# Adaptive modulation in four steps of 256 features with the first projections woven in: a hybrid mLSTM and gMLP layer on eight cores

**Trace summary.** One profiled execution on the slowest core, in us unless ns is written; L12 is line 12 of the kernel. 1 busy time (PEld: TensorE's weight loads), 2 busy tenths in 40 slices (PEclk: granted clock), 3 DMA queues, 4 the chain that ended last, 5 costly groups with the idle time before them and its releaser, 6 DMA issues.

```text
span 883.4 us, 13492 instructions; the slowest of 8 cores (870.7 to 883.4 us)
## 1 busy us (share of the span) xinstructions
PE 835.4 (95%) x5018; PEld 760.1 (86%) x5018; DVE 452.3 (51%) x721; ACT 304.1 (34%) x492; POOL 153.8 (17%) x132
## 2 busy tenths in 40 slices
PE   3749999999999999999999999999999999999995
PEld 1539999999999888888888888888999999988995
DVE  3886877978446222432143224322433566578773
ACT  4445676658445110311121112111326142235330
POOL 1774955773000000000000000000010000000011
PEclk9659888888899999999999999999999999999997
DMA  8857665756465200310031003000576642356751
GB/s 252 242 152 205 182 206 183 211 155 196 142 183 182 82 1 1 96 49 1 1 95 48 1 1 96 25 1 0 148 231 211 206 135 74 121 167 219 210 149 75
DMA packets 32815, 108.91 MB, mean 123 GB/s; under 512 B 3676, under 2 KB 5980, under 8 KB 32112
## 3 DMA queue, kind: packets, MB, share of 16 engines
q1 hardware_dynamic: 21888, 77.15, 30.0%
q0 software_dynamic: 3744, 16.36, 5.2%
q10 hardware_dynamic: 7120, 14.55, 5.2%
HBM read 97.15 MB, written 10.90 MB: 122 GB/s over the span
## 4 chain that ended last, share of the span: by engine, by line
PE 88%; DVE 5%; DMA 3%; issue 2%; ACT 1%; POOL 0%; DVEq 0%; POOLq 0%; ACTq 0%; SPq 0%
PE blk L788 35%; PE blk L828 31%; PE blk L804 8%; PE side L899 5%; DMA wlo_raw<-w_units 3%; PE side L872 2%; PE blk L775 1%; DVE wlo L1101 1%; PE side L939 1%; PE side L937 1%; PE side L997 1%; ACT whi L580 1%; PE side L854 1%; PE side L918 1%; DVE hown_raw L1139 1%
## 5 line engine op out<-in xcount | busy, mean ns | idle before, releaser
L788 PE MATMUL blk<-whi,hrem 128*128 128x512 f32 x896 | 280.6, 389 | 0.0
L1101 DVE TENSOR_TENSOR wlo<-wlo_raw,whi 128x1024 fp32r<-128x1024 f32 x142 | 184.6, 1325 | 84.1 <-ACT whi L580 81.8
L828 PE MATMUL blk<-hown,whi 128*128 128x272 f32 (+1 forms) x1024 | 217.5, 310 | 0.0
L788 PEld LDWEIGHTS blk<-whi,hrem 128*128 128x128 f32 x896 | 168.2, 188 | 34.3
L580 ACT ACTIVATE whi<-wlo_raw 128x1024 fp32r<-128x1024 f32 x144 | 147.5, 1052 | 111.2 <-DMA wlo_raw<-w_units 111.0
L828 PEld LDWEIGHTS blk<-hown,whi 128*128 128x128 f32 x1024 | 179.4, 208 | 0.1
L788 PE MATMUL blk<-wlo,hrem 128*128 128x512 f32 x448 | 174.5, 389 | 0.0
L828 PE MATMUL blk<-hown,wlo 128*128 128x272 f32 (+1 forms) x512 | 160.8, 314 | 10.5 <-DVE hown L1145 10.5
L1186 DVE SCALAR_TENSOR_TENSOR kslot<-blk,ew,kslot 128x256 fp32r<-128x256 f32 x56 | 27.0, 483 | 211.1 <-ACT vslot L623 211.1
L828 PEld LDWEIGHTS blk<-hown,wlo 128*128 128x128 f32 x512 | 106.7, 208 | 10.9 <-issue 10.6
L621 ACT ACTIVATE kslot<-blk,ew 128x256 fp32r<-128x256 f32 x56 | 26.5, 473 | 256.6 <-PE blk L788 233.6
(11 more groups left out here) (254 smaller groups left out, 979.2 us busy)
## 6 DMA issues: line engine op xcount, KB each, us to landing
wlo_raw<-w_units SPq DMA_DIRECT2D x144, 512.0 KB, 4.4
xt<-x_rem ACTq DMA_DIRECT2D x14, 512.0 KB, 4.2
own_d<-stage ACTq DMA_DIRECT2D x20, 272.0 KB, 4.6
run_state<-state POOLq DMA_DIRECT2D x4, 514.0 KB, 5.4
state_d<-run_state POOLq DMA_DIRECT2D x4, 514.0 KB, 4.7
Sh<-state_d POOLq DMA_DIRECT2D x4, 514.0 KB, 5.1
state_out<-Sh POOLq DMA_DIRECT2D x4, 514.0 KB, 6.1
uz<-own_d POOLq DMA_DIRECT2D x1, 1088.0 KB, 14.5
```

The lines of the kernel that those rows point to most:

```text
L788: last = nc.tensor.matmul(b[:, c, :], hrem[l][:, 2 * s.g + c, K, :], wring[r][:, slot_of(n), k * 512:(k + 1) * 512], start=(K == 0 and q = ...
L828: last = nc.tensor.matmul(b[:, f, 0:hi - lo], wring[l][:, slot_of(n), k * DH + f * P:k * DH + (f + 1) * P], src[r][:, K, lo:hi], start=(K ...
L1101: nc.vector.tensor_tensor(wring[1][:, slot_of(n), :], wraw[:, slot_of(n), :], wring[0][:, slot_of(n), :].bitcast(F32), ALU.subtract).then_ ...
```

**Timings so far.**

| What | Value |
|---|---|
| median of 3 runs | 928.62 us (878.13 to 951.78) |
| profiled execution, its own time | 884.93 us |
| its span on the slowest core | 883.4 us |
| TensorE busy | 835.4 us (95%) |
| VectorE, ScalarE, GpSimd busy | 452.3, 304.1, 153.8 us |
| chain that ended last | PE 88%, DVE 5%, DMA 3%, issue 2% |
| DMA over the whole span | 108.91 MB, mean 123 GB/s |

**Task.**

```python
def rmsnorm(x, g):
    return x * lax.rsqrt(jnp.mean(x * x, axis=-1, keepdims=True) + EPS) * g

def layer(x, c, ...):
    mod = silu(c) @ w_ada + b_ada          # (1024) @ (1024 x 3072)
    shift, scale, gate = jnp.split(mod, 3, axis=-1)
    h = rmsnorm(x, norm_g) * (1 + scale) + shift
    q, k, v, o, z_a, g_if, u, v_b, z_b, g_a, g_b = split_cols(h @ w_in)
    ...  # mLSTM scans over chunks of 128 tokens, spatial gating, projections
    return x + gate * (merged @ w_out)
```

**Patch.** The 16 weight units of shift and scale leave the ring for 16 tiles of their own, with a slot each; their high parts have eight slots. Each of four modulation steps now makes shift and scale of the same 256 features. The own tokens are one unit of 272. After each step its feature pair is turned, modulated by VectorE and split. ScalarE and VectorE square and sum the own tokens, which GpSimd did before. The first two q projections take each feature tile as its pair is ready. GpSimd starts the context's tree when the last pair is ready. The later token units come every four thirds of a step, where they came every seven fifths, and spreading a unit's roots moves into the middle of a step.

```diff
+        with ExitStack() as st:
+            mod_raw, mod_lo = raw_and_part(st, "mod_lo", [P, MOD_UNITS, UNIT])
+            mod_hi = sb(st, "mod_hi", [P, MOD_HI, UNIT], F32R)
+            x0 = sb(st, "x0", [P, KT, TOK])
+            rdiag0 = sb(st, "rdiag0", [P, TOK])
+            mod_rows = sb(st, "mod_rows", [4, 2, 512])
+            wif = sb(st, "wif", [P, KT, N_IF])[:, :, :]
         hrem_raw, hrem = zip(*(raw_and_part(early, f"hrem{r}", [P, REM, KT, P]) for r in range(2)))
...
+        def stream(u):
+            return 0 if u == 1 else 1
...
+        def shift_of(k):
+            return 4 * (k // 2) + k % 2
+        SUMS_AT = {s: [] for s in range(len(STEPS))}
+        ROOTS_AT, SCALED_AT, GATES_AT = ({s: [] for s in range(-1, len(STEPS))} for _ in range(3))
+        STEP_OF = [0, 0] + [2 + (u - 2) * 4 // 3 for u in range(2, NU)]
...
-                for n in range(UNITS):
+                def load(n):
                     if n >= RING:
                         sp.wait_ge(w_used, n - RING + 1)
                     sp.dma_start(wraw[:, slot_of(n), :], w_units[n]).then_inc(w_loaded[slot_of(n)], 16)
-                    if n == 1:
+                for m in range(MOD_UNITS):
+                    sp.dma_start(mod_raw[:, m, :], w_mod[m]).then_inc(m_loaded[m], 16)
+                    if m == 1:
                         sp.dma_start(cst[:, 0:N_FIRST], consts[:, 0:N_FIRST]).then_inc(const_loaded, 16)
-                    if n == STEPS[4].units[0]:
+                    if m == 7:
+                        sp.dma_start(wif, w_if).then_inc(wif_loaded, 16)
+                    if m == 11:
+                        load(0)
+                for n in range(1, UNITS):
+                    load(n)
+                    if n == 3:
                         sp.dma_start(cst[:, N_FIRST:], consts[:, N_FIRST:]).then_inc(more_const_loaded, 16)
-                    if n == 2:
-                        sp.dma_start(wif, w_if).then_inc(wif_loaded, 16)
...
+                power(0)
+                pool.wait_ge(pair_ready, PAIRS)
+                pool.wait_ge(wif_split, 1)
+                tree(1)
+                for u in range(1, NU):
+                    early_tree = u <= 2 or STEP_OF[u] - STEP_OF[u - 2] > 2
...
+                def mod_high(m):
+                    act.wait_ge(m_loaded[m], 16)
+                    if m >= MOD_HI:
+                        act.wait_ge(m_used, m - MOD_HI + 1)
+                    nc.scalar.activation(mod_hi[:, m % MOD_HI, :], mod_raw[:, m, :], ACT.Copy).then_inc(m_hi, 1)
...
+                def high_pair(j):
+                    act.wait_ge(pair32, j + 1)
+                    two = slice(2 * j, 2 * j + 2)
+                    nc.scalar.activation(h_unit(0, 0)[:, two, :], h_raw(1, 0)[:, two, :], ACT.Copy).then_inc(pair_hi, 1)
...
+                act.dma_start(x0[:, :, :], x_own).then_inc(x0_loaded, 16)
                 act.wait_ge(c_loaded, 16)
                 nc.scalar.activation(csig[:, :, :], cT[:, :, :], ACT.Sigmoid).then_inc(c_sig, 1)
                 act.wait_ge(c_silu, 1)
                 nc.scalar.activation(few_c[0], csil[:, :, :], ACT.Copy).then_inc(c_hi, 1)
-                load_x(0)
-                for n in STEPS[0].units:
-                    split(n)
+                for m in range(4):
+                    mod_high(m)
+                act.wait_ge(x0_loaded, 16)
+                nc.scalar.activation(h_raw(0, 0), x0[:, :, :], ACT.Square).then_inc(first_sq, 1)
+                for m in range(4, 10):
+                    mod_high(m)
+                high_pair(0)
                 act.wait_ge(wif_loaded, 16)
                 nc.scalar.activation(few_if[0], wif, ACT.Copy).then_inc(wif_hi, 1)
+                for m in range(10, 12):
+                    mod_high(m)
+                high_pair(1)
+                load_x(1)
+                split(0)
+                for m in range(12, 15):
+                    mod_high(m)
+                high_pair(2)
+                mod_high(15)
+                load_x(2)
+                load_x(3)
+                split(1)
+                split(2)
+                high_pair(3)
+                split(3)
...
+                def mod_products(m):
+                    j, uu = m // PER_PAIR, m % PER_PAIR
+                    pe.wait_ge(m_split, m + 1)
+                    if uu == 0 and j >= 2:
+                        pe.wait_ge(rows_taken, j - 1)
+                    for k in range(2):
+                        K = 2 * uu + k
+                        at = C0 + 4 * K
+                        for r in (1, 0):
+                            wt = mod_lo[:, m, :] if r else mod_hi[:, m % MOD_HI, :]
+                            last = nc.tensor.matmul(blk[1][:, j % 2, :], few[:, at:at + P], wt[:, k * 512:(k + 1) * 512],
+                                                    start=(K == 0 and r == 1), stop=(K == KT - 1 and r == 0))
+                    last.then_inc(m_used, 1)
+                def first_products(s, K):
+                    uu, k = K // 4, K % 4
+                    n = s.units[uu]
+                    for f in range(2):
+                        for q, (l, r) in enumerate(PASSES):
+                            last = nc.tensor.matmul(blk[s.p][:, f, 0:TOK], wring[l][:, slot_of(n), k * DH + f * P:k * DH + (f + 1) * P],
+                                                    hown[r][:, K, 0:TOK], start=(K == 0 and q == 0), stop=(K == KT - 1 and q == 2))
+                    return last
+                def block_products(s, between):
...
+                            if uu:
+                                for u in between:
+                                    spread(u)
...
-                        last = nc.tensor.transpose(side[1][:, (4 * j + n) * 4:(4 * j + n + 1) * 4],
-                                                   mod_rows[:, (j % 2) * 512 + n * P:(j % 2) * 512 + (n + 1) * P], ident[0:4, 0:4])
+                        last = nc.tensor.matmul(side[1][:, (4 * j + n) * 2:(4 * j + n + 1) * 2], mod_rows[:, j % 2, n * P:(n + 1) * P],
+                                                sum_parts[0:4, :], start=True, stop=True)
...
+                pe.wait_ge(c_split, 1)
+                for m in range(4):
+                    mod_products(m)
+                pe.wait_ge(const_loaded, 16)
+                sum_squares(0)
+                mod_products(4)
+                mod_products(5)
+                turn_rows(0)
+                mod_products(6)
+                spread(0)
+                for m in range(7, 10):
+                    mod_products(m)
+                turn_rows(1)
+                mod_products(10)
+                mod_products(11)
+                q0, q1 = STEPS[0], STEPS[1]
+                pe.wait_ge(w_split, q0.units[0] + 1)
+                pe.wait_ge(pair_ready, 1)
+                for K in (0, 1):
+                    first_products(q0, K)
+                mod_products(12)
+                mod_products(13)
+                turn_rows(2)
+                pe.wait_ge(pair_ready, 2)
+                for K in (2, 3):
+                    last = first_products(q0, K)
+                last.then_inc(w_used, 1)
+                mod_products(14)
+                mod_products(15)
+                pe.wait_ge(w_split, q0.units[1] + 1)
+                pe.wait_ge(pair_ready, 3)
+                for K in (4, 5):
+                    first_products(q0, K)
+                turn_rows(3)
+                pe.wait_ge(w_split, q1.units[0] + 1)
+                for K in range(4):
+                    first_products(q1, K)
+                pe.wait_ge(w_split, q1.units[1] + 1)
+                for K in (4, 5):
+                    first_products(q1, K)
+                pe.wait_ge(pair_ready, 4)
+                for K in (6, 7):
+                    last = first_products(q0, K)
+                last.then_inc(w_used, 1)
+                for K in (6, 7):
+                    last = first_products(q1, K)
+                last.then_inc(w_used, 2)
...
+                        block_products(s, SCALED_AT[i])
...
-                def modulate_first():
-                    lo, hi, _ = streams(0)[0]
-                    h32 = h_raw(1, 0)[:, :, lo:hi]
-                    A, shift = (t.unsqueeze(2).broadcast_to([P, KT, CTXO]) for t in (modA[:, :, 0], modT[:, 0:KT, 0]))
-                    dve.wait_ge(mod_made, 2)
-                    then(nc.vector.tensor_tensor(h32, h32, A, ALU.mult))
-                    nc.vector.tensor_tensor(h32, h32, shift, ALU.add).then_inc(first_dve, 1)
-                    h32 = h_raw(1, 1)
-                    for tiles in HALVES:
-                        for k in tiles:
-                            last = nc.vector.tensor_scalar(h32[:, k, :], h32[:, k, :], modA[:, k, 1:2], modT[:, k, 1:2], ALU.mult, ALU.add)
-                        last.then_inc(first_dve, 1)
-                    for half in range(2):
-                        span = slice(HALVES[half][0], HALVES[half][-1] + 1)
-                        for u in range(2):
```

(208 more changed lines are left out.)

111 lines of the change are left out of this document (37 added, 74 removed).

**Predicted.** The prediction took the start-up to be bound by waits for weights and the tail behind them, and TensorE to be full afterwards. The fifth step 17 us sooner gave 878 - 17 = 861; it predicted 862 us, 849 to 912.

**After the run.** Change in run time: +4.3%.

The changed kernel takes 917.34 us (median of 10 runs), the kernel before 879.19 us in the same comparison. The ratio is 1.0431, 95% interval 1.0415 to 1.0447: 38 us slower. The 928.62 us given at the start was a median over runs in which some cores ran at a lower clock; the ratio leaves those out.

A forecast was written before the change was run, and what follows sets the result against it.

The forecast's parts named there:

- a gain of some 17: Start-up: later weights come sooner, so the fifth step starts near 81 us instead of 97.88, 17 us earlier.
- Afterwards TensorE is full in both, so the gain stays: Steps after the start-up: TensorE has no idle time in either kernel, so 878 - 17 = 861 us.
- that of the third projection's second half: Third q projection: its second half waits on the first power, behind GpSimd's next tree (1.89 + 5.89 us), to about 70.
- the last weights for the modulation near 42 us: Start-up transfers: about 10.6 MB at 250 GB/s take 42 us, so the last modulation unit still lands near 42.
- the last pair of features some 11 us behind: Start-up, VectorE's fixed order behind the last weights: some 11 us of work, last pair ready near 54 us.
- the last modulation products of the kernel before wait for weights: Start-up of the kernel before: the last 16 modulation products, from 41.35 us, wait for weights.
- no product is removed: Whole kernel: the change removes none of TensorE's products.
- the bytes stay: Start-up transfers: unchanged, with 16 units of 0.52 MB, x, constants and a ring unit about 10.6 MB.
- GpSimd's trees hold up the third projection: Start-up: context tree starts after the last pair, next tree precedes the first power; 7 us of TensorE lost.
- The other outcome, a loss: VectorE's longer order holds the last pair to 75 us: up to 888 us; slower by over 2% given 0.08.

**Why the prediction was wrong.**

It forecast 862 us, a gain of some 17; the change cost 38 us (917.34 against 879.19).

**The main cause is one that the prediction did not price: the new order of work in the steps behind the start-up.** The change moved the spreading of a token unit's roots from behind a step's products into their middle, and the scaling of that unit on VectorE from the head of a step to behind the first weight split. The split waits for ScalarE's high part of the weights, which stands behind ScalarE's modulation of the unit before, which waits for VectorE's scaling of that one. So scaling, modulation (3.2 us), high parts and split form a round of some 11 us for each unit where units follow step by step, against some 6.3 us for a step of TensorE at full clock. With the two pieces put back in their old places and all else as changed, the kernel took 892.5 us, 24.8 us less, and TensorE's waits for low parts of weights fell from 24.2 to 3.5 us on one core. The same order brought alone into the kernel before made it 20.3 us slower (902.06 against 881.77). Both runs moved the spreading and the scaling together, so which of the two closes the round is not shown. The failed step is "Afterwards TensorE is full in both, so the gain stays": TensorE was idle 27.2 us between the second projection and the keys and values, where before it was idle 6.7, and the stretch grew by 30.7 us, as the same products also ran at a lower granted clock (0.94 against 0.98 on one core). The prediction counted one wait of this kind, that of the third projection's second half, and none for the units after it.

**The second cause lies in the start-up: VectorE stood waiting for TensorE, where the prediction counted VectorE's work alone.** The prediction put the last weights for the modulation near 42 us and the last pair of features some 11 us behind. The first half held: the weights had landed by 38 us, and DMA moved 319 GB/s from 22 to 44 us and 32 GB/s after. The second did not: VectorE took the low part of the last of these weights at 65.81, the last modulation products started at 67.18, and the last pair was ready at 77.87, not near 54. VectorE was busy only 13.40 and 11.45 us of the two stretches of 22 us from 22 to 66, where it had been busy 18.29 and 17.92, so it was not bound by its work. It waited 14.3 us for TensorE to turn modulation rows to columns, because TensorE took that turn up only behind products whose weights VectorE had to split first, and while it waited VectorE split nothing further. The Trainium skill, page "TensorE: Matmul & The Clock Gate", section "Architectural detail", states that ScalarE's and VectorE's queues are strict FIFO; the traces agree, as VectorE idled 4.7 us at one such wait and no subtraction behind it began earlier. With the first three turns issued as soon as their rows were copied, nothing else changed, the kernel took 899.74 us, 17.6 us less, and the second projection ended at 66.9 and not 82.0 us.

With both orders mended the kernel took 878.39 us, a ratio of 0.9996 to the kernel before (0.9977 to 1.0015). So the two explain the loss, and what is left of the change is neither gain nor loss. Of the forecast 17 us the start-up then does give some 10 (second projection ended at 66.9 and not 77.1 us). By the start of the keys and values 4 are left (269.7 and not 273.6), and TensorE's idle time in between is 12.2 us, still 5.5 more than before. Where those went was not isolated.

**Smaller steps.** The prediction had the last modulation products of the kernel before wait for weights. The trace of that kernel, slowest core, has the last wait ahead of them for the roots of the tokens, which GpSimd makes (1.92 us from 37.06) and VectorE puts on a diagonal:

```profile
39.64 1.30 PE L854 MATMUL side<-rdiag,cst 128*128 128x128 f32 x4 [1.48 <-DVE rdiag L1118]
```

The sixteen products then ran from 41.35 to 47.92 without a gap; the last transfer of weights in that chain ended earlier, at 33.73.

That no product is removed and that the bytes stay was right (108.92 MB against 108.91). That GpSimd's trees hold up the third projection was right, at 4.3 us of TensorE and not 7. On the slowest core TensorE waited 0.96 us for the context's tree and 2.53 us for a weight split that VectorE began only after the sum of that tree; and 0.80 us in the middle of the projection, behind a split that stood after VectorE's own wait of 3.22 us for the power that follows the second tree. The other outcome, a loss, was named too, with VectorE's longer order holding the last pair to 75 us: the pair did come at 77.87, by waits and not by its 20 us of subtractions, and the price set on it, 888 us, lacked the later steps altogether. Units spaced by 4/3 of a step and not 7/5 changed nothing: with the old spacing the kernel took 916.83 us.

**What to carry to other kernels.**

Where two engines each work in a fixed order, write down the round before moving one piece: what does it wait for, what stands ahead of that on the other engine, and does that in turn wait for this piece of one step earlier? If it closes, the round's length is compared with the step of the engine that should be full; here it was 11 us against some 6.3, with every engine but TensorE far from full. When a start-up is cut into interleaved pieces, put the short piece that the next engine blocks on ahead of the long ones that are ready later, and price an interleave by its waits, as the busy times of the engines only give its lower bound.

**What the runs showed that was not expected.**

Up to the keys and values, the changed kernel did not care about TensorE's clock. In the profiled execution before, cores 0 and 1 were granted 0.82 of full speed from 88 to 200 us while core 3 had 1.00, and they reached the keys and values at 282.8 and 281.2 us against 270 to 275 for the others. After, core 3 had 0.78 from 80 to 200 us and core 0 0.96; they came there at 309.8 and 307.6, with TensorE idle 17.7 us on core 3 and 30.2 on core 0. On the core with the slower clock the products filled part of the waits, and the arrival did not move. A stage whose end does not move with a slower core's clock is not bound by that core's TensorE, and this can be read from one profile before any experiment.
